# The +1 of the decay on GpSimd in a two-operation form, with its planned duration lowered to match

**Trace summary.** One profiled execution on the slowest core, in us unless ns is written; L12 is line 12 of the kernel. 1 busy time (PEld: TensorE's weight loads), 2 busy tenths in 40 slices (PEclk: granted clock), 3 DMA queues, 4 the chain that ended last, 5 costly groups with the idle time before them and its releaser, 6 DMA issues.

```text
span 2181.7 us, 63346 instructions; the slowest of 8 cores (2170.2 to 2181.7 us)
## 1 busy us (share of the span) xinstructions
PE 1842.7 (84%) x23025; PEld 1086.8 (50%) x23025; DVE 1357.9 (62%) x2669; ACT 1232.2 (56%) x2561; POOL 403.4 (18%) x514
## 2 busy tenths in 40 slices
PE   5788878878888798899989888878789878889997
PEld 2344656655545554444444555565545555444444
DVE  1566566557666646677566666645667664577666
ACT  3665666645666735562355766674557763556223
POOL 0023233223222200000002323323313320000000
PEclk8898999998989999999999999999899999999999
DMA  8120000110101254431461100021000115534206
GB/s 192 49 40 2 17 2 18 32 40 31 21 2 22 41 173 147 107 109 40 127 181 20 22 2 2 10 54 41 31 9 14 22 22 159 155 113 120 44 29 226
DMA packets 66738, 135.84 MB, mean 62 GB/s; under 512 B 9728, under 2 KB 21248, under 8 KB 62848
## 3 DMA queue, kind: packets, MB, share of 16 engines
q1 hardware_dynamic: 60384, 94.80, 13.3%
q0 software_dynamic: 6048, 36.98, 9.5%
HBM read 126.69 MB, written 42.04 MB: 77 GB/s over the span
## 4 chain that ended last, share of the span: by engine, by line
PE 56%; ACT 14%; DVE 13%; issue 12%; DMA 2%; SPq 1%; POOL 1%; DVEq 0%; ACTq 0%; POOLq 0%
PE p L1164 35%; ACT L1466 3%; PE p L1186 2%; ACT work L1492 2%; DVE hT L1765 2%; PE p L1423 2%; PE p L1258 2%; PE py L1186 2%; PE p L1395 1%; PE p L1269 1%; ACT work L1482 1%; PE p L1243 1%; DVE work L2055 1%; PE px L1303 1%; PE p L1277 1%
## 5 line engine op out<-in xcount | busy, mean ns | idle before, releaser
L1164 PE MATMUL p<-hT,ws 128*128 128x512 bf16 (+2 forms) x4176 | 821.9, 352 | 72.2 <-DVE hT L1765 28.0
L1164 PEld LDWEIGHTS p<-hT,ws 128*128 128x128 bf16 x4176 | 378.9, 102 | 438.5 <-issue 145.1
L1466 ACT ACT_TABLE_LOAD x199 | 255.3, 1283 | 4.7 <-PEq L2292 1.1
L1503 ACT ACTIVATE work<-work 128x512 bf16<-128x512 f32 (+1 forms) x200 | 106.1, 559 | 142.1 <-DVE work L1774 43.1
L2170 POOL TENSOR_TENSOR Hp<-Hsum,eend 128x128 f32<-128x128 f32 x128 | 64.8, 506 | 548.1 <-DVE Hsum L1896 543.7
L1164 PE MATMUL p<-yTa,ws 128*128 128x512 bf16 (+1 forms) x640 | 147.9, 354 | 0.9 <-DVE work L1774 0.9
L1164 PE MATMUL p<-yTb,ws 128*128 128x512 bf16 (+1 forms) x640 | 147.8, 354 | 0.0
L1578 ACT CAST work<-p 128x512 bf16<-128x512 f32 (+1 forms) x168 | 96.9, 578 | 64.6 <-PE p L1258 64.2
L1896 DVE TENSOR_TENSOR Hsum<-Hp,px 128x128 f32<-128x128 f32 x128 | 36.5, 285 | 153.4 <-PE px L1313 139.1
L1482 ACT ACTIVATE work<-p,prm 128x512 f32<-128x512 f32 (+1 forms) x130 | 81.6, 627 | 87.4 <-PE p L1164 78.8
L1774 DVE TENSOR_TENSOR work<-work,p 128x512 f32<-128x512 f32 (+1 forms) x160 | 93.9, 603 | 58.9 <-PE p L1164 56.9
(11 more groups left out here) (192 smaller groups left out, 3595.8 us busy)
## 6 DMA issues: line engine op xcount, KB each, us to landing
xd<-work SPq DMA_DIRECT2D x96, 256.0 KB, 2.2
work<-xd SPq DMA_DIRECT2D x96, 256.0 KB, 5.4
work<-xT SPq DMA_DIRECT2D x64, 256.0 KB, 7.1
ws<-w_even POOLq DMA_DIRECT2D x14, 1024.0 KB, 8.4
ws<-w_odd POOLq DMA_DIRECT2D x14, 1024.0 KB, 9.2
yT<-work SPq DMA_DIRECT2D x32, 256.0 KB, 2.2
ws<-w_even POOLq DMA_DIRECT2D x8, 768.0 KB, 6.8
Hs<-swkv SPq DMA_DIRECT2D x8, 512.0 KB, 3.6
```

The lines of the kernel that those rows point to most:

```text
L1164: ins = mm(M.ps[ps[0]][:, cols], lhsT=M.WS[slot[0]][:, w0 + k * 128:w0 + (k + 1) * 128], rhs=src(k, sl), start=k == 0, stop=k == 7)
L1466: e.add_instruction(mybir.InstLoadActFuncSet(name=M.nc.get_next_instruction_name(), engine=mybir.EngineType.Activation, act_func_set_id=fu ...
L1503: A(out=M.b[k % 2][:, 0:n], in_=M.xb[tb % 2][:, k, 0:n], func=AF.Square).then_inc(*B.on("act_norm", ("sq",) + s["b"]))
```

**Timings so far.**

| | before |
|---|---|
| time, median of 2 runs | 2189.62 us (2184.62 to 2194.63) |
| profiled execution, its time | 2182.77 us |
| its span on the slowest core | 2181.7 us (cores 2170.2 to 2181.7) |
| PE busy | 1842.7 us (84%) |
| DVE busy | 1357.9 us (62%) |
| ACT busy | 1232.2 us (56%) |
| POOL busy | 403.4 us (18%), 514 instructions |

**Task.**

```python
def even_layer(h, ...):
    proj = h @ w_in
    ...
    r, k, v, wl, al = jnp.split(shifted, ...)
    w_log = (-jax.nn.softplus(-(w0 + jnp.tanh(wl) @ w2)) - 0.5).astype(jnp.float32)
    decay = jnp.exp(-jnp.exp(w_log))            # = exp(-exp(-0.5) * sigmoid(w0 + tanh(wl) @ w2))
    a = jax.nn.sigmoid(a0 + al @ a2)
    kk = heads(k * k_k) ; kk = kk / norm(kk)
    k = k * (1 + (a - 1) * k_a)
    y, new_wkv = wkv7_scan(rh, heads(decay), kh, vh, kk, ah, wkv_state)
    ...
```

**Patch.** The instruction of `p2` on `fw` becomes a multiplication by one followed by the addition of one, in place of a lone addition. Its values stay the same. The planned duration of `p2` on GpSimd goes from 2.3 to 1.35 us. The ranks of the streams move into a table, `RANKS`, with the values that they had, so no priority changes.

```diff
--- before.py
+++ after.py
@@ -303,7 +303,7 @@
 
 WAYS = {
     "nsq": "A.64", "nmm": "P.3", "nfin": "A1.12 V4.7", "lora": "P1.8 A.8 V.82", "lorb": "A.65 V.5",
-    "p1": "P.32", "pt": "A1.32", "p2": "G2.3", "p3": "V1.3", "p4": "A1.15", "p5": "G.41",
+    "p1": "P.32", "pt": "A1.32", "p2": "G1.35", "p3": "V1.3", "p4": "A1.15", "p5": "G.41",
     "k0": "P1.8", "k1": "A.85|V.1", "kx": "V.75", "k2": "A.72", "ks": "P.3", "k3": "A1.15", "k4": "V.75",
     "r0": "P1.8", "r1": "A.85|V.1", "rx": "V.75", "v0": "P1.8", "v1": "A.85|V.1", "vx_": "V.75 G.8",
     "j0": "G1.45", "j1": "V1.45|G1.7", "jb": "P.3", "j2": "V1.42|G1.4", "j3": "V1.35",
@@ -323,6 +323,8 @@
 TICK = 1.0
 DRAIN = 0
 BANKT = 0.01
+RANKS = dict(chains=1, epis=3.09, batches=2, lora=3.37, joins=1.8, k=1.7, decays=4.74, r=2.04, v=4.88, mixlock=0.5, mixearly=0, mixlate=5, mixper=2,
+             out=5, adds=2.98, norms=0, odd=1.6, d1=2.8, mixC=3.3, gates=3.95, oddout=4.4, oddadds=2.67, oddnorms=1.37, first=1.7)
 FENCES = ("init", "even", "wopen", "evenout", "oddload", "evenload", "odd", "finish")
 SWITCH = 1.41
 LOAD = 14.0
@@ -1008,10 +1010,14 @@
             it["eends"] = ([("HS",) + it["id"] + (q,) for q in range(2)] if smp else
                            [("Hb", L, pg, tb * 8 + 8), ("Hp", L, pg, tb * 8 + 7)])
             items.append(it)
-    return [Stream(1, gen_chains(P, L, items)), Stream(3.09, gen_epis(P, L, items)), *[Stream(2 + 0.1 * j, gen_batches(P, L, items, j)) for j in range(2)],
-            Stream(3.37, gen_lora(P, L, items)), Stream(1.8, gen_joins(P, L, items)), Stream(1.7, gen_part(P, L, items, "k", "j1")),
-            Stream(4.74, gen_decays(P, L, items)), Stream(2.04, gen_part(P, L, items, "r", "j2")),
-            Stream(4.88, gen_part(P, L, items, "v", "j3")), Stream(lambda: 0.5 if P.claims else 0 if P.past.get(("mixA", L), 0) < 2 * P.past.get(("preps", L), 0) else 5, gen_mixAs(P, L)), Stream(0, gen_evenx(P, L)), Stream(5, gen_out(P, L)), Stream(2.98, gen_adds(P, L)), Stream(0, gen_norms(P, L + 1))]
+    R = RANKS
+    return [Stream(R["chains"], gen_chains(P, L, items)), Stream(R["epis"], gen_epis(P, L, items)),
+            *[Stream(R["batches"] + 0.1 * j, gen_batches(P, L, items, j)) for j in range(2)],
+            Stream(R["lora"], gen_lora(P, L, items)), Stream(R["joins"], gen_joins(P, L, items)), Stream(R["k"], gen_part(P, L, items, "k", "j1")),
+            Stream(R["decays"], gen_decays(P, L, items)), Stream(R["r"], gen_part(P, L, items, "r", "j2")), Stream(R["v"], gen_part(P, L, items, "v", "j3")),
+            Stream(lambda: R["mixlock"] if P.claims else R["mixearly"] if P.past.get(("mixA", L), 0) < R["mixper"] * P.past.get(("preps", L), 0) else R["mixlate"],
+                   gen_mixAs(P, L)),
+            Stream(0, gen_evenx(P, L)), Stream(R["out"], gen_out(P, L)), Stream(R["adds"], gen_adds(P, L)), Stream(R["norms"], gen_norms(P, L + 1))]
 
 
 
...
@@ -2115,7 +2122,7 @@
             it, q = s["it"], s["q"]
             n = TBS[it["tb"]][1]
             pool.wait_ge(("tanh", 0) + it["t"][q]["w"])
-            ts(out=M.fw[:, 0:n], in0=M.fw[:, 0:n], scalar1=1.0, scalar2=None, op0=ALU.add).then_inc(
+            ts(out=M.fw[:, 0:n], in0=M.fw[:, 0:n], scalar1=1.0, scalar2=1.0, op0=ALU.mult, op1=ALU.add).then_inc(
                 *B.on("pool_prep", ("w1",) + it["id"] + (q,)))
             pool.wait_ge(("tanh", 1) + it["t"][q]["a"])
             ts(out=M.fa[:, 0:n], in0=M.fa[:, 0:n], scalar1=0.5, scalar2=0.5, op0=ALU.mult, op1=ALU.add).then_inc(
```

More of the change, by code:

```diff
@@ L1125, in odd_streams @@
 def odd_streams(P, L):
-    return ([Stream(1.6, gen_odd(P, L)), Stream(0, gen_xloads(P, L))] + [Stream(2.8, gen_d1s(P, L, s)) for s in range(3)] +
-            [Stream(3.3, gen_mixCs(P, L, s)) for s in range(2)] +
-            [Stream(3.95, gen_gates(P, L)), Stream(4.4, gen_out(P, L)), Stream(2.67, gen_adds(P, L)), Stream(1.37, gen_norms(P, L + 1))])
+    R = RANKS
+    return ([Stream(R["odd"], gen_odd(P, L)), Stream(0, gen_xloads(P, L))] + [Stream(R["d1"], gen_d1s(P, L, s)) for s in range(3)] +
+            [Stream(R["mixC"], gen_mixCs(P, L, s)) for s in range(2)] + [Stream(R["gates"], gen_gates(P, L)), Stream(R["oddout"], gen_out(P, L)),
+             Stream(R["oddadds"], gen_adds(P, L)), Stream(R["oddnorms"], gen_norms(P, L + 1))])
 def make_plan():
@@ L1141, in make_plan @@
         P.want(L, *(begin if L == 0 else even if L % 2 == 0 else odd))
-    lay(P, [Stream(1.7, gen_first(P))] + [s for L in range(4) for s in (even_streams(P, L) if L % 2 == 0 else odd_streams(P, L))])
+    lay(P, [Stream(RANKS["first"], gen_first(P))] + [s for L in range(4) for s in (even_streams(P, L) if L % 2 == 0 else odd_streams(P, L))])
     P.step("finish")
```

**Estimate beforehand.** TensorE was taken to bound the even layers, but loosely, with some 223 us of waits. From 2189.6 us, 3 us of direct gain and 7 us of loss by the order gave about 2194 us, range 2170 to 2222.

**After the run.** The edit cost 1.0% of the run time.

| | before | after |
|---|---|---|
| median | 2187.34 us (14 runs) | 2212.28 us (15 runs) |
| ratio, 95% interval | | 1.0104 (1.0078 to 1.0130) |
| profiled execution, span of the slowest core | 2181.7 us | 2220.8 us |

The kernel became slower by 1.0%, about 23 us. The page of the kernel after, slowest core: GpSimd lost 31 us of busy time (403.4 before), TensorE gained 35 (1842.7 before), and GpSimd's share of the chain that ended last went from 1% to 0%. TensorE's idle time in the whole span is almost as it was, 339 us before and 343 after (span less busy time).

The account below looks back on a forecast made before the run.

Parts of the forecast that it names:

- The instruction: GpSimd's addition on `fw` in the even layers: about 615 ns instead of 1531 ns, 29 us less of GpSimd's busy time.
- Its worth: Direct gain from the shorter GpSimd step in the even layers: 2 to 5 us, as little of it lies on the path.
- The order: Shorter planned p2 reorders the rest of both even layers, redistributing waits: leaning to a loss of some 5 to 10 us.
- The strongest other way: Even layers: each half's preparation finishes sooner, batches and chains are fed earlier, a tenth of TensorE's waits goes; about 2167 us.

Follow-up runs that it names:

- the plan with 0.5 us: The kernel after with GpSimd's p2 planned at 0.5 us in place of 1.35 us: ratio 1.0048 (1.0026 to 1.0070), median 2200.54 us.

**Why the prediction was right within its range, and short in one term.**

The prediction put the kernel at 2194 us, 4 us above the time before, in a range of 2170 to 2222. It took 2212.28 us, about 23 us above. The time lies in the range because the range is wide; the forecast change was a fifth of the measured one. The main cause is the new order of the engines' steps in the second even layer, which the shorter planned duration brought about.

**The instruction: right.** The prediction put the two-operation form at about 615 ns in place of 1531 ns, from the neighbouring instruction with the same two operations and shape. It took 621 ns, its neighbour 654 ns in the same trace. The Trainium skill, "GPSIMD Engine Reference", section 4.1 "Engine selection", calls GpSimd's one-input elementwise operations roughly line-rate. That can't hold of both forms here, since the lone addition took 2.5 times as long for the same elements (1531 against 621 ns); the measurement decides.

**Its worth: right in the old order.** The prediction counted 2 to 5 us, since VectorE's scan waited only 7.9 us for the addition and GpSimd itself waited 160.5 us for its input. With the new instruction in the old order the kernel took 0.9981 of the time before (0.9969 to 0.9994), that is 4 us of 2187. GpSimd's busy time fell by 29 us there, so some 25 lay off the path. GpSimd's wait for the tanh isn't where they went: it was 158.0 us in that run, and 182 to 183 us in both kernels with the new order, whichever form the addition had. In the new order the fast form was worth more, some 10 us (1.0148 with the lone addition against 1.0104; the intervals allow 2 to 17 us).

**The order: right in direction, a quarter of its size.** The prediction reckoned that the new plan would lose 5 to 10 us, from 5% of the 223 us for which TensorE waits in the even layers. It lost some 27 us: the whole change, at 1.0104, against the same instruction in the old order, at 0.9981, is a ratio of 1.012. This is the step that was mis-sized, and it makes the main cause of the result: **the planned duration of one GpSimd step, 1.35 in place of 2.3 us, reordered the engines, and the order in the second even layer is worse by about 20 us.** Two runs show it from both sides: with the old, slow instruction in the new order the kernel still took 1.0148 of the time before; with the new instruction and the new order in the first even layer alone it took 0.9982. In the traces the second even layer grew from 725.7 to 745.8 us, and it was back at 722.8 us once its order was. The term was also sought in the wrong place, in TensorE's waits: on core 2, whose second even layer grew by 23.3 us, TensorE's idle time there grew by 2.8 us, and its busy time by 20.5, of which 6.8 are more filling matmuls and 13.8 the same 8622 matmuls of the kernel taking longer.

**What in the order.** One place was separated. At the layer's head, ScalarE's exponentials of the first decay came ahead of the last norm's squares and a tanh, with three table loads of 1.28 us in place of one, and the last norm took 14.9 in place of 11.5 us; with that undone alone the kernel still took 1.0096 (1.0073 to 1.0119), and the layer 747.0 us. So the larger part lies behind the head. A second order, with the plan changed only from the eighth of the layer's 20 halves on, loses too, 1.0091 (1.0062 to 1.0120): its first thirteen halves started within 1.2 us of the fast order (the new order in the first even layer alone), and halves 17 to 19 between 10.7 and 30.5 us late. It shows that a change of the order behind the layer's first seven halves is enough for a loss, not that the kernel after lost its time there, as that one was already 9 to 15 us late from its twelfth to its fifteenth half, 340 to 440 us into the layer. Which exchange of steps sets the loss off wasn't isolated and stays open. A wait of ScalarE for a projection between 420 and 600 us of the layer, 12.1 and 14.2 us in the two slow orders against at most 2.5, is a part of it that the rows show, not a proven cause.

**TensorE's clock is a part of the loss.** In that stretch the granted clock was 0.98 in the fast order, 0.96 in the kernel after and 0.93 in the one changed from the eighth half on. Over the whole second even layer TensorE stood at 1.2 rather than 2.4 GHz for 80 us before the change and for 98 after it (medians of the cores). In the order changed from the eighth half on, two cores with the same matmuls took 741.1 us with 111 us at 1.2 GHz and 731.8 us with 84. From this rate, 0.35 us for each us at the lower level, I estimate that about 6 of the 20 us lost in the second even layer come through the clock; in the order changed from the eighth half on it would be about 10 of 15. No run held the clock and changed the order, so the split stays an estimate. What the engine did ahead of a fall doesn't settle why it came: on core 0 of that order TensorE was busy for 7.6 of the 10 us ahead of one of the longest stretches at 1.2 GHz, the 10 us from 429 us into the layer. The Trainium skill, "TensorE: Matmul & The Clock Gate", Part 1, says that the throttled state is the default and activity lifts it. At the start of the kernel before the trace agrees: core 0's TensorE was busy for 31 of the first 60 us, at a granted clock of 0.82. Between the three orders it doesn't show, as TensorE was busy for 157.7, 153.8 and 157.9 of the 180 us, fillers included.

**The strongest other way did not come.** The prediction's way to a faster kernel was that the preparation gets through sooner and feeds the matrix work earlier. In the second even layer of the new order the scan of the first half came 8.5 us earlier than before, and those of the ninth, eighteenth and nineteenth 20 to 28 us later.

**What to carry to other kernels.**

When a duration in a scheduler's table is corrected, time two kernels: the new code in the old order and the new order with the old code. Here they read 0.9981 and 1.0148, and the gain was hidden under a reordering over six times its size. A true duration doesn't promise a better order. Read the scheduler's own total before the run: it rose by 9 us for this change (2326.6 to 2335.5), which warned of a loss, though not of its size. It doesn't rank orders this close, though: it put the plan with 0.5 us 9 us ahead of the order before, which was the faster by 0.5%, and it put the one changed from the eighth half on 2 us behind, which was slower by 0.9%. A loss of the order is found by cutting the traces at events, not at fixed times, and by giving the new order back layer by layer. A busy engine isn't proof of work done: here TensorE's idle time hardly grew, and the loss stood in fillers and in its own matmuls taking longer.

**What was not expected of the hardware.**

GpSimd ran multiplication and addition on 128x512 f32 with two constants in 621 ns, and the addition alone, with one constant, in 1531 ns: the form with more arithmetic is 2.5 times as fast. At 128x128 the two took 319 and 533 ns, so the difference grows with the elements (910 and 214 ns). No run tried another operation with one constant, so what about the lone addition is slow stays open.
